# Identity products in TensorE's waits at the first and last expert block of a hybrid decoder trunk

### Which function is being tuned?

```python
SEQ, D_MODEL, MOE_EXPERTS, MOE_TOPK, MOE_HIDDEN = 512, 1024, 16, 2, 256

def hierarchical_moe(h, w_group, b_group, w_expert, b_expert, w1, w3, w2):
    ...                                    # top-1 group, top-2 experts inside it
    combine = jnp.sum(jax.nn.one_hot(expert_id, MOE_EXPERTS) * e_w[..., None], axis=1)
    hid = jax.nn.silu(jnp.einsum('td,edf->tef', t, w1)) * jnp.einsum('td,edf->tef', t, w3)
    out = jnp.einsum('tef,efd->td', hid * combine[..., None], w2)
    return out.reshape(b, l, d)

def reference(x, c, ...):
    for i in range(2):
        ...                                # mixer: SSD in layer 0, sparse attention in layer 1
        x = x + gate_m * y
        h = rms_norm(x) * norm_ffn[i] * (1.0 + scale_f) + shift_f
        x = x + gate_f * hierarchical_moe(h, ...)
    return x
```

### Which lines change?

Identity products are issued at four places of `moe`, which is called once for each layer: three between the transposes of the first block and its `up`, three between the last block's `up` and its `turn_hidden`, one between that and the last `down`, and two behind the branch over the overflow blocks, before the wait for the last block's gated rows. The later ones go to bank 0. Nothing is removed.

```diff
                 turn_rows(0)
+                busy(3)
                 up(0)
                 turn_rows(1)
...
                 up_part(RUNS - 1, range(1, KD)).then_inc(sem(f"pe_h.{l}"), 1)
+                busy(3, 0)
                 turn_hidden(RUNS - 1)
+                busy(1, 0)
                 down(RUNS - 1)
...
                 pe.wait_ge(sem(f"a_pick.{l}"), count(f"a_pick.{l}", 1))
+                busy(2, 0)
                 pe.wait_ge(sem(f"d_last.{l}"), count(f"d_last.{l}", 1))
```

### Where does the old version spend its time?

The page is one execution under the profiler, slowest core; times in us unless marked ns, Lnnn a source line. Parts: engine busy times, 40 slices in busy tenths (PEclk is TensorE's granted clock), DMA queues, the critical chain, the costliest instruction groups (busy, mean ns, idle before and its releaser), DMA issues.

```text
span 1278.7 us, 15214 instructions
## 1 busy us (share of the span) xinstructions
PE 1195.9 (94%) x4951; PEld 638.9 (50%) x4951; DVE 660.8 (52%) x1418; ACT 378.1 (30%) x960; POOL 187.9 (15%) x281
## 2 busy tenths in 40 slices
PE   5999999999999999997999987999889998899997
PEld 3565656666656644444344434444554444444442
DVE  2368667677676754356322335148865425432235
ACT  2134444444443421031211214112264442122120
POOL 1012322222322231001000021101200000100002
PEclk9999999999999999997999998999999999899999
DMA  9940994716526344696799979000390007599995
GB/s 328 341 126 25 358 301 123 254 58 213 193 75 249 125 172 139 247 367 239 318 422 420 421 304 296 0 1 1 66 330 1 1 9 287 203 414 422 421 419 214
DMA packets 102425, 284.51 MB, mean 223 GB/s; under 512 B 18407, under 2 KB 51479, under 8 KB 86096
## 3 DMA queue, kind: packets, MB, share of 16 engines
q1 hardware_dynamic: 82816, 246.18, 51.2%
q10 hardware_dynamic: 13488, 21.52, 5.0%
q0 software_dynamic: 6048, 15.91, 3.5%
HBM read 270.76 MB, written 27.33 MB: 233 GB/s over the span
## 4 chain that ended last, share of the span: by engine, by line
PE 67%; issue 11%; DVE 9%; DMA 4%; DVEq 3%; ACT 3%; POOL 1%; SPq 1%; ACTq 0%; POOLq 0%
PE bank L752 54%; DMA wts<-in_moe_w 3%; PE bank L923 2%; DVE work L1790 2%; DMA work<-in_ada_w 1%; PE bank L1101 1%; DVE wts L1790 1%; PE bank L1063 1%; POOL work L742 1%; PE bank L1334 1%; PE bank L1321 1%; ACT work L1407 1%; DVE x_res L1790 1%; PE bank L931 1%; SPq L467 1%
## 5 line engine op out<-in xcount | busy, mean ns | idle before, releaser
L752 PE MATMUL bank<-wts 128*128 128x512 f32 (+1 forms) x1312 | 458.5, 502 | 7.0 <-DVE x_res L2272 6.5
L752 PE MATMUL bank<-wts,work 128*128 128x512 f32 (+1 forms) x1088 | 377.7, 598 | 13.9 <-DVEq L2184 6.8
L752 PEld LDWEIGHTS bank<-wts 128*128 128x128 f32 x1312 | 245.2, 191 | 183.0 <-issue 167.9
L752 PEld LDWEIGHTS bank<-wts,work 128*128 128x128 f32 (+1 forms) x1088 | 147.8, 167 | 211.5 <-issue 195.2
L1407 ACT ACTIVATE work<-bank 128x512 f32<-128x512 f32 (+2 forms) x122 | 63.8, 540 | 170.7 <-PE bank L752 114.4
L1790 DVE SCALAR_TENSOR_TENSOR work<-work,bank 128x256 f32<-128x256 f32 x58 | 24.3, 419 | 172.7 <-ACT work L1625 151.7
L752 PE MATMUL bank<-work 128*64 128x512 f32 (+2 forms) x336 | 104.5, 575 | 5.5 <-DVE work L2148 4.6
L1790 DVE SCALAR_TENSOR_TENSOR work<-work 128x512 f32<-128x512 f32 (+5 forms) x123 | 94.2, 767 | 27.3 <-ACT work L1694 19.2
L1790 DVE SCALAR_TENSOR_TENSOR wts<-wts,cond 128x1024 f32<-128x1024 f32 x68 | 87.9, 1292 | 4.1
L1625 ACT ACTIVATE work<-bank 128x256 f32<-128x256 f32 x26 | 10.0, 384 | 227.5 <-PE bank L752 227.5
L712 POOL DMA_INDIRECT work<-xn_rows,work x26 | 26.1, 1004 | 261.4 <-PE bank L1101 217.1
(11 more groups left out here) (244 smaller groups left out, 1314.9 us busy)
## 6 DMA issues: line engine op xcount, KB each, us to landing
wts<-in_moe_w SPq DMA_DIRECT2D x90, 1024.0 KB, 22.8
wts<-in_ada_w SPq DMA_DIRECT2D x10, 4096.0 KB, 13.4
work<-in_moe_w SPq DMA_DIRECT2D x24, 1024.0 KB, 24.0
wts<-in_ssd_w_in SPq DMA_DIRECT2D x15, 1024.0 KB, 11.2
xn<-in_moe_w SPq DMA_DIRECT2D x12, 1024.0 KB, 15.8
slot_rows<-work ACTq DMA_DIRECT2D x24, 512.0 KB, 8.0
wts<-in_ssd_w_in SPq DMA_DIRECT2D x16, 512.0 KB, 12.3
work<-running_sums ACTq DMA_DIRECT2D x32, 256.0 KB, 3.7
```

Of the source, the lines that this page charges most:

```text
L752: return pe.matmul(out, lhsT, rhs, start=(k == 0), stop=(k == n - 1))
```

### How fast was the old version?

| | before |
|---|---|
| median of 3 runs | 1281.03 us |
| lowest to highest | 1280.59 to 1286.25 us |
| profiled execution | 1280.43 us |
| its span | 1278.7 us |
| mean granted TensorE clock | 0.988 |
| TensorE matmul busy | 1195.9 us (94%) |
| VectorE, ScalarE, GpSimd busy | 660.8, 378.1, 187.9 us |
| DMA, mean over the span | 223 GB/s |

### What happened to the run time?

The kernel needs nearly the same time, 0.49% more.

The changed kernel takes 1289.96 us (median of 7 runs, 1286.89 to 1290.53) beside 1283.04 us of the kernel before in the same measurement (median of 7): ratio 1.0049, 95% interval 1.0035 to 1.0062, or +6.9 us on the medians (the ratio alone would be +6.3). It is slower by half a per cent, clear of the noise, and above the range given.

A forecast was written before the change was run, and what follows sets the result against it. TensorE was taken to set the pace of the expert blocks, waiting for VectorE and ScalarE at first and last block. 0.7 + 0.7 + 1.0 and 0.7 + 0.7 - 1.7, about +2 us on 1281, gave 1283.0 us, range 1278.0 to 1287.0.

The forecast's parts named there:

- The mechanism: Expert blocks: products in TensorE's queue are free only as long as their wait, and pay only by keeping the clock up.
- the way back from the branch: Two products behind the branch, 1.7 us: +1.0 us in layer 0, 0 to 1.5, say +0.7, in layer 1.
- The clock: Last `down` of layer 1, 5.35 us at granted 0.50: with the gap filled it should stay at 1.00, -1.7 us.
- First block: Three products, 2.6 us, against a 1.73 us wait plus tails: `up(0)` 0.7 us later in layer 0, mostly absorbed in layer 1.
- Last block: Three products and one in waits of 1.44 and 0.47 us: with the tails about 0.7 us too much in each layer.

### Why was the prediction wrong?

The mechanism stood in the prediction (a product in TensorE's queue is free only inside a wait, and can pay only through the clock). What failed is its account of the time behind the last `down`, where TensorE passes a branch: it had the saved clock pass on in full and the two products there cost no more than their length. In the profiled executions the changes of all stretches add up to 8.7 us where the prediction's terms add up to 2.1. Of the 6.6 us between, 4.4 lie behind the last `down`, and the rest in products that outlast their waits.

- **Main cause: the way back from the branch (said: +1.0 us in layer 0, and +0.7 - 1.7 in layer 1 with the clock).** From the start of the last `down` on, layer 0 is 3.06 us longer, 1.7 of it a new fall of the clock, and layer 1, its saved clock included, 1.33 us longer. The two products do not stand in the wait for the gated rows. TensorE is back from the branch only 3.04 and 2.72 us after the `down`'s end, when the rows, which were ready about 1.5 us after it, are long there. The prediction saw such an idle time in layer 0, but in layer 1 it took the wait of 1.51 us for VectorE as all that stood there. In the kernel before, the last `down` of layer 1 was slow at the low clock and hid the branch; a `down` at the full clock uncovers it. So layer 1 lost 3.0 us behind the `down`: the scatter starts 4.5 us after its end instead of 1.5.
- **The runs that show it.** With the load of the overflow count, the branches and the skipped code left out of TensorE's program, the nine products follow the `down` at once and cost 2.6 us on a kernel before without that code, instead of 6.9. With the two products moved ahead of the branch all nine cost 3.5 us. So 3.4 to 4.3 of the 6.9 us go when TensorE's idle time behind the branch is removed or filled; by the intervals such a difference is good to some 2.5 us. To leave the two products out is not enough: the other seven alone still cost 4.6 us (ratio 1.0037, 1.0021 to 1.0053), where the prediction's terms give +0.4: the idle time stays (2.55 us in layer 0, with a fall of the clock behind it), and the products in the blocks outlast their waits. The two alone measured +2.1 us, not clear of zero, beside +1.7 forecast.
- **The clock (said: -1.7 us in layer 1).** The saving was exact: the last `down` of layer 1 fell from 5.35 to 3.65 us at a full granted clock. But of that the scatter saw less: with the seven products in the blocks alone it started 1.19 us earlier after the `down`'s begin, a little less than the products ahead of the `down` had cost (1.40 us). And the prediction put a new fall of the clock in layer 0 at nothing. It came behind the branch and cost the changed kernel 1.7 us (1.2 in the two products, 0.5 in the scatter), as much as layer 1 saved. The scatter took 8.80 us with the blocks' products alone, 8.27 with the branch's alone and 10.16 with the last block's alone, against 7.10 before. So filling one wait did not keep the clock up; it fell some microseconds later.
- **First block (said: +0.7 us, in layer 1 absorbed).** The size was right, +0.78 us in each layer. It was not absorbed: from the first `up` of layer 1 to the `down` of the last block but one the kernel takes 139.6 us, 139.5 before, and TensorE still waits 1.4 us for expert weights near its end. The transfers come later with it: their queue itself waits 32.8 us in that layer (32.4 before), in its largest group of waits, for buffers that TensorE frees.
- **Last block (said: +0.7 us in each layer).** It was +1.33 and +1.40 us: the four products take about 3.4 us of the queue in place of waits of 1.44 and 0.47 us, and the prediction allowed too much for the tails of the records ahead of them; the sizes leave 0.1 to 0.2 us for these.

What stays open: why the clock falls in layer 0's scatter in one kernel and not in another. Each kernel has one profiled execution, and the times of one kernel vary by 3 to 8 us between executions. The kernels whose trace shows the fall had left TensorE idle for 2.55 to 3.59 us ahead of the scatter or the products; the kernel before had 2.38 us there and no fall. But in layer 1 of the changed kernel the 2.72 us of idle time behind the branch were followed by no fall, so the length of the idle time alone does not decide it. That the idle time has a part in it, and that the fall would not have come in any case, was not shown.

### What carries over to other kernels?

Filler work in the queue of the engine that sets the pace must be sized to end before the wait does: in these traces the waits took up the idle time that the profile prints and only 0.1 to 0.2 us more. What the clock gives back must be followed to the next wait: here it stopped at the return from a branch. If a wait lies behind a branch, fill it ahead of the branch. A delay ahead of a wait for a transfer is not absorbed where the transfer waits for a buffer that the same engine frees.

### What did the hardware show that was not expected?

- TensorE's way over a branch that skips a long stretch of code is far from free. In layer 0 the first product behind it came 6.04 to 7.25 us after the last `down` began, that is 2.38 to 3.59 us after it ended, and 7.20 us with two more products queued ahead of the branch, so it runs beside queued products. In layer 1 it was at times shorter, 5.25 us at most in one run.
- The return follows an instruction fetch. The profile counts the transfers of queue q8 (number, MB, share of 16 engines), in the kernel before and in the same kernel without TensorE's branch:

```profile
q8 instruction: 37, 0.61, 0.2%
q8 instruction: 33, 0.54, 0.2%
```

The four that are missing are two of 16 KB around the last `down` and the scatter of each layer. With the branch, the first of the two took 0.93 to 1.55 us. In ten of the twelve passages (six kernels, two layers) the first product that had to come behind the branch began 1.48 to 1.60 us after that transfer had ended, also in two of them where the profile names VectorE's queue as what ended the wait; in the changed kernel the transfers ended at 766.13 and 1270.36 us and the products began at 767.63 and 1271.84. In the other two, in layer 1 with the slow `down`, it began later, after VectorE's rows or the end of the `down`. How much of the time ahead of the fetch goes to the load of the count is not shown.
- The branch instruction by itself would not explain this idle time: the Trainium skill, page "Advanced Engine Details and Errata", section "Control Flow Timing", gives about 0.1 us for a compare-and-branch. No run here measures one alone. The Trainium skill, page "Runtime: NRT & Kernel Launch", section "Instruction fetch mechanics", says that a taken branch to code outside the two pages held must wait for a fetch. The traces agree, with the transfers that come with the branch and are gone without it.
- Where the granted clock fell in layer 0 behind the branch, TensorE had been idle for 2.55 to 3.59 us just before. The clock stayed at its lower level (0.50) for 3.4 us in three kernels, which cost 1.7 us each time, and for 6.8 us in the one with the last block's products alone, which cost 3.1. In all eight traces it fell once, or once more, between 774 and 783 us, in the idle time behind that scatter.
